# Per-token norm factors taken out of the routing rows and out of the result of a streaming encoder step

## Chip, cores, metric

One core of one Trainium2 chip. The metric is the device time of one execution in microseconds (us). Three executions of the kernel before took 1501.81, 1501.95 and 1503.29 us, median 1501.95.

## What is computed

One inference step of a two-layer encoder over T = 320 tokens (256 prompt, 64 sample) of width 1024, all in float32. Layer 0 is a pooling mixer, a dense SwiGLU (3584 wide) and a gated embedding; then a shared K/V projection; layer 1 is attention, a top-2-of-8 SwiGLU of experts and a gated embedding; a final RMSNorm gives the result. The two places of this case:

```python
h = _rmsnorm(x, g_ffn[i])                 # y = x * rsqrt(mean(x*x) + EPS) * g
logits = h @ w_router + b_router          # 8 experts
vals, idx = lax.top_k(logits, 2); gates = jax.nn.softmax(vals)
# every expert computes _swiglu(h) for the tokens that chose it, weighted by its gate
...
return _rmsnorm(x, g_final)               # the result, tokens in rows
```

## The kernel before

The program is written out by hand for each engine, with semaphores between them; nothing is reordered by a compiler. The residual lives transposed in SBUF: `xT` holds 8 chunks `c` of 128 channels by 320 tokens. Weights come from HBM in units of 1 MB: SyncE loads a unit into one of six `raw` slots, ScalarE rounds it to a high part (`hi`, L419), VectorE makes the low part (`lo`, L1102), and TensorE multiplies with three matmuls for each product (`mm3`, L692 is the line of all matmuls that go through `mm`). A plain float32 matmul through `mm` runs on TensorE as two passes, each a weight load and a matmul; a transpose is one pass.

**The norms** (L1109 to L1137, L431 to L436, L713): ScalarE squares each chunk of `xT`; VectorE adds the squares up; one matmul with `ones` (L715) sums over the partitions and so gives the sum for all 320 tokens in every partition; ScalarE takes the root of the 128x320 tile (L436) and VectorE its reciprocal (L1111). `scaled` (L1133) then makes eight chunks `hT = xT * g * rstd`.

**Routing** (TensorE L948 to L1005, ScalarE L616 to L648, VectorE L1366 to L1462, POOL L384 to L394). After the last output projection matmul TensorE does the norm matmul, three of eight `embed` products (the per-layer embedding, nothing to do with routing), the logits with `wr` as weights and `hT` moving (8 expert rows by 320 tokens, L960), and, between transposes of `hT` to token rows (`rows`, L970), a transpose of the logits (L977) to tokens in partitions. The bias is added by ScalarE before that (L626). VectorE picks the top two (L1383 to L1401), waits for one small exponential of ScalarE (L631), makes gates, and POOL splits them in three parts. VectorE then makes a selection matrix `Pm` for the first expert (L1422); TensorE turns it into slot numbers (`slot_info`); VectorE makes the row index `ix` (L1436). ScalarE meanwhile copies the token rows from PSUM to `hrow` in six halves (L635), and SyncE stores them to `rows_dram` in three blocks (L291). POOL waits for the index and for all three stores and gathers the 128 rows of the first expert with an indirect DMA (L382); TensorE transposes them back (`gather`, L992), but only after the eighth `embed` has been copied out (L1004); ScalarE and VectorE split them (L641, L1107); the first expert matmul follows. SyncE's queue waits for the gathered rows too (L292) before it goes on to load weights.

**Experts.** Eight turns, each of 42 units, whose order is fixed in `SEQ`.

**The end** (`gate_phase(1, ...)` and after). For each chunk VectorE scales a gate product, ScalarE takes its sigmoid, VectorE multiplies and adds to `xT`; the squares of `xT` follow two chunks later. Then the norm, `scaled(G_FIN)` into `hT`, and four stores of two chunks each to `yT`, which the host transposes (L310 to L313):

```python
for c in range(0, KC, 2):
    sp.wait_ge(h_ready, KC + c + 2)
    sp.dma_start(yo[:, c:c + 2, :], hT[:, c:c + 2, :]).then_inc(y_stored, 16)
```

Of the kernel before, what the change touches and what calls it, by code (L numbers as in the profile page):

```python
# [21 lines left out]
ALU = mybir.AluOpType  # L22
# [3 lines left out]
P = 128  # L26
# [40 lines left out]
EBANK = (4, 5, 6, 0, 2, 3, 5, 6)  # L67
STATB = {1: 7, 2: 7, 3: 7, 4: 7, 5: 7, 6: 7}
# [7 lines left out]
def build(nc, A):  # L76
    ctx = ExitStack()
    with ctx:
# [28 lines left out]
        br = sb("br", [NE, 1])  # L107
        lgT = sb("lgT", [NE, T])
# [52 lines left out]

        def squared(k):
            return sq3 if k < 5 else hT
# [48 lines left out]
        lgT_done, lgT_ready = sem("lgT_done"), sem("lgT_ready")  # L212
# [9 lines left out]
            "y_ready", "y_summed", "y_back", "yT_done", "y_added", "stepped"))  # L222
        PT_ready, yh_ready, yl_ready, scat_done, gate_ready, gpart_ready = (sem(n) for n in (
# [5 lines left out]
        def _(sp):  # L229
# [80 lines left out]
            yo = A["yT"].rearrange("(k p) t -> p k t", p=P)  # L310
            for c in range(0, KC, 2):
                sp.wait_ge(h_ready, KC + c + 2)
                sp.dma_start(yo[:, c:c + 2, :], hT[:, c:c + 2, :]).then_inc(y_stored, 16)  # L313
            sp.wait_ge(pool_stored, 32)
            sp.wait_ge(kv_stored, 80)
            sp.wait_ge(y_stored, 64)
# [90 lines left out]
        def _(act):  # L407
# [29 lines left out]

            def high_g(s, g, k, c0=0, c1=KC):

                for c in range(c0, c1):  # L440
                    act.wait_ge(x_ready, KC * (k - 1) + (c | (k == 1)) + 1)
                    nc.scalar.activation(operand(Ah, s, c), xT[:, c, :], ACT.Copy, scale=vec[:, g, c:c + 1]).then_inc(hh_ready, 1)
# [71 lines left out]
            def gate_phase(layer, k, s, g, q, r, ahead):  # L514
# [12 lines left out]
                for c in range(KC):  # L527
# [6 lines left out]
                    if layer and c >= 2:  # L534
                        squares(k + 1, c - 2, c - 1)
                if layer:
                    squares(k + 1, KC - 2, KC)
                    table(ACT.Sqrt)
                    root(k + 1)
# [76 lines left out]
            for u in range(4):  # L616
                squares(4, 2 * u, 2 * u + 2)
                if u < 2:
                    hi(Q_O + u + 4)
            root(4)  # L620
            table(ACT.Exp)
            for n in range(3):
                embedding(1, Q_EMB, n)
            act.wait_ge(small_loaded, 48)
            act.wait_ge(lgT_done, 1)
            nc.scalar.activation(lgT[:, :], PS[0:NE, 0, 0:T], ACT.Identity, bias=br[:, :]).then_inc(lgT_ready, 1)  # L626

            for n in range(6):
                if n == 3:
                    act.wait_ge(top_ready, 1)  # L630
                    nc.scalar.activation(rt[:, :, 1], rt[:, :, 0], ACT.Exp).then_inc(gexp_ready, 1)  # L631
                act.wait_ge(hrow_done, n + 1)
                t, half = n // 2, n % 2
                r = TS if t == 2 else P
                nc.scalar.activation(hrow[0:r, t, 512 * half:512 * half + 512], PS[0:r, 2 + n, :], ACT.Copy).then_inc(hrow_ready, 1)  # L635
# [8 lines left out]
            for n in range(3, KC):  # L644
# [45 lines left out]
        def _(pe):  # L690
# [22 lines left out]
            def norm(k):  # L713
                pe.wait_ge(sum_ready, k)
                mm(PS[:, STATB[k], 0:T], ones[:, :], squared(k)[:, 0, :], True, True).then_inc(stat_done, 1)  # L715

# [96 lines left out]
            def embed(layer, q, ns):  # L813
# [4 lines left out]
                for n in ns:  # L818
# [4 lines left out]
                    elif n >= 6:  # L823
                        pe.wait_ge(eple_ready, KC + n - 4)
# [4 lines left out]
            def gate_phase(layer, k, s, q, r):  # L829
# [14 lines left out]
                if layer:  # L844
                    pe.wait_ge(gsc_ready, KC * 2)
                    norm(k + 1)
# [100 lines left out]
            outputs(KC - 1)  # L947
            for u in range(4):  # L948
# [5 lines left out]
            norm(4)  # L954
            embed(1, Q_EMB, range(3))

            pe.wait_ge(small_loaded, 48)
            for k in range(KC):
                pe.wait_ge(h_ready, k + 1)
                last = mm(PS[0:NE, 0, 0:T], wr[:, k, :], hT[:, k, :], k == 0, k == KC - 1)  # L960
            last.then_inc(lgT_done, 1)

            def rows(n):

                t, half = n // 2, n % 2
                r = TS if t == 2 else P
                if n == 2:
                    pe.wait_ge(eple_ready, KC + 3)
                for q in range(4):
                    last = nc.tensor.transpose(PS[0:r, 2 + n, P * q:P * q + P], hT[:, 4 * half + q, P * t:P * t + r], ident[:, :])  # L970
                last.then_inc(hrow_done, 1)

            rows(0)
            pe.wait_ge(lgT_ready, 1)
            for t in range(3):
                n = TS if t == 2 else P
                last = nc.tensor.transpose(PS[0:n, 1, NE * t:NE * t + NE], lgT[:, P * t:P * t + n], ident[0:NE, 0:NE])  # L977
            last.then_inc(lg_done, 1)
            for n in range(1, 6):
                rows(n)  # L980
# [18 lines left out]

            pe.wait_ge(P_ready, 1)  # L1000
            slot_info()
            pe.wait_ge(hrow_ready, 6)
            embed(1, Q_EMB, range(3, KC))
# [84 lines left out]
        def _(v):  # L1088
# [43 lines left out]

            def scaled(g):  # L1133

                for c in range(KC):
                    nc.vector.scalar_tensor_tensor(out=hT[:, c, :], in0=xT[:, c, :], scalar=vec[:, g, c:c + 1], in1=rstd[:, :],  # L1136
                                                   op0=ALU.mult, op1=ALU.mult).then_inc(h_ready, 1)  # L1137
# [240 lines left out]
            norm(4)  # L1378
            scaled(G_FFN1)

            v.wait_ge(consts, NCONST + 2)
            v.wait_ge(lg_done, 1)
            nc.vector.tensor_copy(lg[:, 0:2, :], PS[:, 1, 0:2 * NE].rearrange("p (t e) -> p t e", t=2))  # L1383
            link(nc.vector.tensor_copy(lg[0:TS, 2, :], PS[0:TS, 1, 2 * NE:3 * NE]))
# [142 lines left out]
            norm(6)  # L1527
# [85 lines left out]
```

## Time and profile before

| | us |
|---|---|
| median of three executions | 1501.95 |
| the profiled execution | 1503.93 |
| its span on the core | 1502.2 |
| end of the last output projection matmul | 471.7 |
| start of the first expert matmul | 497.69 |
| start of the first store of the result | 1496.62 |

The profile is one execution, shown as the program's instructions on each engine: PE is TensorE's matmuls and PEld its weight loads, DVE is VectorE, ACT is ScalarE, POOL is GpSimd, SP is SyncE (SPq is its queue of DMA issues). Times are from the start of the span. TensorE is busy for 97% of the span, VectorE 81%, ScalarE 67%. The chain of waits follows the work back from the last instruction to what released each step; "issue" in it is time in which an engine waited for nothing that the profile shows. A timeline row gives start, length, engine, line, operation, tiles and count; a row of several instructions gives their total. "PEclk" is the granted share of TensorE's full clock (2.4 GHz).

### The profile page before, as it was taken

What the parts mean: (1) busy time and instruction counts of PE and PEld (TensorE: products, weight loads), DVE (VectorE), ACT (ScalarE), POOL (GpSimd) and SP (SyncE); (2) the same over time, 40 slices, a digit from 0 to 9 for tenths busy, and PEclk for the clock granted to TensorE, in tenths of its full rate; (3) what the DMA queues carried; (4) which work ended last, traced back from release to release, by engine and by line L of the source; (5) the groups of instructions that cost most, each with busy time, mean ns of one, the idle gap of its engine ahead of it and who ended that gap; (6) DMA issues with size and microseconds to landing.
All of it is one profiled execution on the core that took longest, in us unless ns stands there. A gap on an engine that the chain in (4) does not pass through costs nothing.

```text
span 1502.2 us, 23058 instructions
## 1 busy us (share of the span) xinstructions
PE 1457.0 (97%) x7942; PEld 1277.2 (85%) x7942; DVE 1209.7 (81%) x1448; ACT 1007.1 (67%) x1271; POOL 34.9 (2%) x62
## 2 busy tenths in 40 slices
PE   5999999999998999999999999999999999999996
PEld 5999999999977888888888888888888888888776
DVE  6645455458876799999989999899989999999886
ACT  4433334346684777877877877777787787787673
POOL 2000000000000000000000000000000000000000
PEclk9999999999999999999999999999999999999998
DMA  9443343435502899999999999999999999999941
GB/s 350 143 168 140 140 169 141 145 144 189 173 39 95 300 377 386 364 389 387 363 395 385 353 404 375 375 390 374 371 399 369 390 377 377 391 364 405 363 159 36
DMA packets 66820, 437.59 MB, mean 291 GB/s; under 512 B 8484, under 2 KB 12196, under 8 KB 15697
## 3 DMA queue, kind: packets, MB, share of 16 engines
q1 hardware_dynamic: 63584, 426.77, 73.6%
q0 software_dynamic: 2768, 9.89, 2.5%
q8 instruction: 31, 0.51, 0.1%
q10 hardware_dynamic: 416, 0.26, 0.1%
q14 instruction: 21, 0.16, 0.0%
HBM read 428.11 MB, written 8.77 MB: 291 GB/s over the span
## 4 chain that ended last, share of the span: by engine, by line
PE 91%; DVE 5%; ACT 1%; issue 1%; DMA 1%; SPq 0%; POOL 0%; DVEq 0%; ACTq 0%
PE PS L692 89%; PE PS L1027 2%; DVE s_Sl L1102 1%; DMA s_raw<-in_w_trunk 1%; PE PS L992 0%; DVE s_rstd L1111 0%; DVE s_Al L1115 0%; ACT s_Sh L419 0%; DVE s_hT L1136 0%; DVE s_st L1331 0%; DVE s_G L1273 0%; DVE s_Al L1107 0%; DVE s_G L1346 0%; PE PS L1052 0%; DVE s_G L1268 0%
## 5 line engine op out<-in xcount | busy, mean ns | idle before, releaser
L1102 DVE TENSOR_TENSOR s_Sl<-s_raw,s_Sh 128x1024 fp32r<-128x1024 f32 x798 | 938.6, 1220 | 130.2 <-ACT s_Sh L419 127.4
L419 ACT ACTIVATE s_Sh<-s_raw 128x1024 fp32r<-128x1024 f32 x798 | 800.0, 1052 | 223.6 <-PE PS L692 222.8
L692 PE MATMUL PS<-s_Sh,s_Ah 128*128 128x512 f32 x1344 | 529.6, 394 | 1.2 <-DVE s_Al L1107 1.2
L692 PE MATMUL PS<-s_Sh,s_Al 128*128 128x512 f32 x1344 | 523.9, 390 | 0.0
L692 PE MATMUL PS<-s_Sl,s_Ah 128*128 128x512 f32 x1344 | 523.3, 389 | 0.0
L692 PE MATMUL PS<-s_Ah,s_Sh 128*128 128x320 f32 x1008 | 316.6, 314 | 9.6 <-DVE s_xT L1184 4.5
L692 PE MATMUL PS<-s_Al,s_Sh 128*128 128x320 f32 x1008 | 313.5, 311 | 0.0
L692 PE MATMUL PS<-s_Ah,s_Sl 128*128 128x320 f32 x1008 | 313.3, 311 | 0.0
L692 PEld LDWEIGHTS PS<-s_Sh,s_Al 128*128 128x128 f32 x1344 | 252.2, 188 | 53.1
L692 PEld LDWEIGHTS PS<-s_Sh,s_Ah 128*128 128x128 f32 x1344 | 252.4, 188 | 52.2 <-issue 1.4
L692 PEld LDWEIGHTS PS<-s_Sl,s_Ah 128*128 128x128 f32 x1344 | 252.6, 188 | 50.6
L692 PEld LDWEIGHTS PS<-s_Ah,s_Sh 128*128 128x128 f32 x1008 | 190.9, 189 | 13.6 <-issue 7.7
L692 PEld LDWEIGHTS PS<-s_Al,s_Sh 128*128 128x128 f32 x1008 | 191.0, 190 | 0.4
L692 PEld LDWEIGHTS PS<-s_Ah,s_Sl 128*128 128x128 f32 x1008 | 191.0, 189 | 0.0
L1107 DVE TENSOR_TENSOR s_Al<-PS,s_Ah 128x512 fp32r<-128x512 f32 (+1 forms) x88 | 55.2, 646 | 10.1 <-ACT s_Ah L641 4.6
L468 ACT ACTIVATE s_sq<-s_sq 128x640 f32<-128x640 f32 x14 | 10.3, 739 | 75.0 <-DVE s_sq L1206 63.7
L661 ACT ACTIVATE s_G<-PS 128x512 f32<-128x512 f32 x56 | 33.5, 598 | 36.4 <-PE PS L692 36.4
L1107 DVE TENSOR_TENSOR s_Al<-s_G,s_Ah 128x640 fp32r<-128x640 f32 x14 | 11.5, 824 | 41.6 <-ACT s_Ah L472 41.6
L1206 DVE TENSOR_TENSOR s_sq<-PS,s_rstd 128x640 f32<-128x640 f32 x14 | 11.5, 823 | 41.3 <-PE PS L692 41.3
L472 ACT ACTIVATE s_Ah<-s_G 128x640 fp32r (+1 forms) x14 | 10.2, 738 | 51.3 <-PE PS L692 47.0
L1475 DVE TENSOR_TENSOR s_G<-s_G,PS 128x512 f32<-128x512 f32 x56 | 38.0, 679 | 0.0
L1027 PEld LDWEIGHTS PS<-s_ident,s_G 128*128 128x128 f32 x224 | 27.8, 141 | 7.4 <-DVE s_G L1475 0.5
(189 smaller groups left out, 576.0 us busy)
## 6 DMA issues: line engine op xcount, KB each, us to landing
s_raw<-in_w_moe SPq DMA_DIRECT2D x336, 1024.0 KB, 6.1
s_raw<-in_w_trunk SPq DMA_DIRECT2D x63, 1024.0 KB, 4.8
y_dram<-s_G POOLq DMA_DIRECT2D x3, 512.0 KB, 4.0
s_xT<-in_xT SPq DMA_DIRECT2D x2, 640.0 KB, 12.2
out_yT<-s_hT SPq DMA_DIRECT2D x4, 320.0 KB, 2.4
s_G<-in_x_rows SPq DMA_DIRECT2D x2, 512.0 KB, 5.8
rows_dram<-s_G SPq DMA_DIRECT2D x2, 512.0 KB, 2.8
s_G<-y_dram SPq DMA_DIRECT2D x2, 512.0 KB, 7.4
```

Of the source, the lines that this page charges most:

```text
L419: nc.scalar.activation(Sh[:, q % NSPL, o:o + UNIT // 2], raw[:, q % NRAW, o:o + UNIT // 2], ACT.Copy).then_inc(hi_ready, 1)
L468: nc.scalar.activation(sg, gmt, ACT.Silu).then_inc(silu_done, 2)
L472: nc.scalar.activation(view(Ah, o, 2 * T), src, ACT.Copy).then_inc(gh_ready, 1)
L661: nc.scalar.activation(sgm[:, b % 2, :], PS[:, 2 + 2 * (b % 2), :], ACT.Silu).then_inc(msilu_done, 1)
L692: return nc.tensor.matmul(out, w, m, start=start, stop=stop, **kw)
L1027: done = nc.tensor.transpose(PS[:, 0, P * q:P * q + P], gum[:, b % 2, P * q:P * q + P], ident[:, :])
L1102: last = nc.vector.tensor_tensor(Sl[:, q % NSPL, o:o + UNIT // 2], raw[:, q % NRAW, o:o + UNIT // 2], Sh[:, q % NSPL, o:o + UNIT // 2].bit ...
L1107: return nc.vector.tensor_tensor(out, x, high.bitcast(F32), ALU.subtract).then_inc(done, 1)
L1206: nc.vector.tensor_tensor(gmt, PS[:, bank:bank + 2, 0:T], rstd2, ALU.mult).then_inc(gm_ready, 1)
L1475: nc.vector.tensor_tensor(gum[:, b % 2, :], sgm[:, b % 2, :], PS[:, 3 + 2 * (b % 2), :], ALU.mult).then_inc(gum_ready, 1)
```

## The change

Routing no longer waits for `hT = xT * g * rstd`. ScalarE writes `xT * g` chunk by chunk behind the squares (`weighted`), and TensorE transposes those unscaled rows and multiplies them with the router weights; now the unscaled rows are the weights and `wr` moves (128x8), so that the logits come out with tokens in partitions. The sum of squares is taken by three matmuls with one moving column (`norm_columns`), so that root and reciprocal are 128x1 columns (`stdc`, `rsc`). The factor is applied to each token, that is to each partition: by VectorE to the logits, together with the bias, and by ScalarE while it copies the rows out of PSUM. The `embed` products move behind the row transposes, and their copies on ScalarE behind the row copies. PSUM banks are dealt out anew. At the end the same is done with `xw = xT * g`: 24 transposes to rows, then ScalarE copies the first 512 columns and VectorE the last 512 of each token block with the factor, and SyncE stores three blocks of rows; the host no longer transposes. The diff, with the lines that only declare semaphores left out and indentation shortened:

```diff
@@ -64,8 +64,9 @@
-EBANK = (4, 5, 6, 0, 2, 3, 5, 6)
-STATB = {1: 7, 2: 7, 3: 7, 4: 7, 5: 7, 6: 7}
+EBANK = (4, 0, 5, 2, 6, 3, 4, 0)
+LBANK = (7, 1, 7)
+STATB = {1: 7, 2: 7, 3: 7, 4: 1, 5: 7, 6: 7}
...
@@ -104,8 +105,8 @@
-br = sb("br", [NE, 1])
-lgT = sb("lgT", [NE, T])
+br = sb("br", [P, NE])
+stdc, rsc = sb("stdc", [P, 3]), sb("rsc", [P, 3])
...
@@ -159,6 +160,8 @@
+xw, yrows = view(G, 4 * T, KC * T, KC), view(G, 12 * T, 3 * D, 3)
...
@@ -307,13 +310,14 @@
-    yo = A["yT"].rearrange("(k p) t -> p k t", p=P)
-    for c in range(0, KC, 2):
-        sp.wait_ge(h_ready, KC + c + 2)
-        sp.dma_start(yo[:, c:c + 2, :], hT[:, c:c + 2, :]).then_inc(y_stored, 16)
+    for t in range(3):
+        r = TS if t == 2 else P
+        sp.wait_ge(yfirst_ready, t + 1)
+        sp.wait_ge(ysecond_ready, t + 1)
+        sp.dma_start(A["y"][P * t:P * t + r, :], yrows[0:r, t, :]).then_inc(y_stored, 16)
-    sp.wait_ge(y_stored, 64)
+    sp.wait_ge(y_stored, 48)
...
@@ -435,6 +439,17 @@
+    def root_columns(k):
+        act.wait_ge(stat_done, k + 1)
+        nc.scalar.activation(stdc[:, 0:2], PS[:, STATB[k], 0:2], ACT.Sqrt, bias=eps[:, :], scale=1.0 / D)
+        nc.scalar.activation(stdc[0:TS, 2:3], PS[0:TS, STATB[k], 2:3], ACT.Sqrt, bias=eps[0:TS, :], scale=1.0 / D).then_inc(std_ready, 1)
+    def weighted(g, k, c0, c1):
+        out = hT if k == 4 else xw
+        for c in range(c0, c1):
+            act.wait_ge(x_ready, KC * (k - 1) + c + 1)
+            nc.scalar.activation(out[:, c, :], xT[:, c, :], ACT.Copy, scale=vec[:, g, c:c + 1]).then_inc(h_ready, 1)
...
@@ -533,10 +548,18 @@
                 squares(k + 1, c - 2, c - 1)
+                weighted(G_FIN, k + 1, c - 2, c - 1)
         if layer:
-            squares(k + 1, KC - 2, KC)
+            for c in (KC - 2, KC - 1):
+                squares(k + 1, c, c + 1)
+                weighted(G_FIN, k + 1, c, c + 1)
             table(ACT.Sqrt)
-            root(k + 1)
+            root_columns(k + 1)
+            act.wait_ge(rs_ready, 2)
+            for t in range(3):
+                r = TS if t == 2 else P
+                act.wait_ge(hrow_done, 7 + t)
+                nc.scalar.activation(yrows[0:r, t, 0:512], PS[0:r, t, :], ACT.Copy, scale=rsc[0:r, t:t + 1]).then_inc(yfirst_ready, 1)
...
@@ -614,25 +637,23 @@
     for u in range(4):
-        squares(4, 2 * u, 2 * u + 2)
+        for c in (2 * u, 2 * u + 1):
+            squares(4, c, c + 1)
+            weighted(G_FFN1, 4, c, c + 1)
         if u < 2:
             hi(Q_O + u + 4)
-    root(4)
+    root_columns(4)
     table(ACT.Exp)
-    for n in range(3):
-        embedding(1, Q_EMB, n)
-    act.wait_ge(small_loaded, 48)
-    act.wait_ge(lgT_done, 1)
-    nc.scalar.activation(lgT[:, :], PS[0:NE, 0, 0:T], ACT.Identity, bias=br[:, :]).then_inc(lgT_ready, 1)
+    act.wait_ge(rs_ready, 1)
     for n in range(6):
+        t, half = n // 2, n % 2
+        r = TS if t == 2 else P
+        act.wait_ge(hrow_done, 4 + t if half else t + 1)
+        nc.scalar.activation(hrow[0:r, t, 512 * half:512 * half + 512], PS[0:r, EBANK[n], :], ACT.Copy,
+                             scale=rsc[0:r, t:t + 1]).then_inc(hrow_ready, 1)
         if n == 3:
             act.wait_ge(top_ready, 1)
             nc.scalar.activation(rt[:, :, 1], rt[:, :, 0], ACT.Exp).then_inc(gexp_ready, 1)
-        act.wait_ge(hrow_done, n + 1)
-        t, half = n // 2, n % 2
-        r = TS if t == 2 else P
-        nc.scalar.activation(hrow[0:r, t, 512 * half:512 * half + 512], PS[0:r, 2 + n, :], ACT.Copy).then_inc(hrow_ready, 1)
...
@@ -641,7 +662,7 @@
     hi(Q_O + 6)
-    for n in range(3, KC):
+    for n in range(KC):
...
@@ -713,6 +734,13 @@
+    def norm_columns(k):
+        pe.wait_ge(sum_ready, k)
+        for t in range(3):
+            r = TS if t == 2 else P
+            last = mm(PS[0:r, STATB[k], t:t + 1], squared(k)[:, 0, P * t:P * t + r], ones[:, 0:1], True, True)
+        last.then_inc(stat_done, 1)
...
@@ -820,8 +848,10 @@
                 pe.wait_ge(x_ready, KC + n + 1)
-            elif n >= 6:
-                pe.wait_ge(eple_ready, KC + n - 4)
+            elif n < 6:
+                pe.wait_ge(hrow_ready, n + 1)
+            else:
+                pe.wait_ge(eple_ready, KC + n - 5)
...
@@ -842,8 +872,24 @@
         if layer:
+            def turned(t, c, bank):
+                r = TS if t == 2 else P
+                return nc.tensor.transpose(PS[0:r, bank, P * (c % 4):P * (c % 4) + P], xw[:, c, P * t:P * t + r], ident[:, :])
+            pe.wait_ge(h_ready, KC + 4)
+            for t in range(3):
+                for c in range(4):
+                    last = turned(t, c, t)
+                last.then_inc(hrow_done, 1)
+            pe.wait_ge(h_ready, KC + 7)
+            for t in range(3):
+                for c in range(4, 7):
+                    turned(t, c, 3 + t)
-            norm(k + 1)
+            norm_columns(k + 1)
+            pe.wait_ge(h_ready, KC + 8)
+            for t in range(3):
+                turned(t, 7, 3 + t).then_inc(hrow_done, 1)
...
@@ -945,39 +991,38 @@
+    def rows(half):
+        for t in range(3):
+            r = TS if t == 2 else P
+            for q in range(4):
+                last = nc.tensor.transpose(PS[0:r, EBANK[2 * t + half], P * q:P * q + P], hT[:, 4 * half + q, P * t:P * t + r], ident[:, :])
+            last.then_inc(hrow_done, 1)
+    def logits(k0, k1, blocks):
+        for k in range(k0, k1):
+            for t in blocks:
+                r = TS if t == 2 else P
+                last = mm(PS[0:r, LBANK[t], 8 + NE * t:8 + NE * t + NE], hT[:, k, P * t:P * t + r], wr[:, k, :], k == 0, k == KC - 1,
+                          skip_group_check=True)
+        return last
     for u in range(4):
-    norm(4)
-    embed(1, Q_EMB, range(3))
+    pe.wait_ge(h_ready, 4)
+    rows(0)
-    for k in range(KC):
-        pe.wait_ge(h_ready, k + 1)
-        last = mm(PS[0:NE, 0, 0:T], wr[:, k, :], hT[:, k, :], k == 0, k == KC - 1)
-    last.then_inc(lgT_done, 1)
-    def rows(n):
...
-        if n == 2:
-            pe.wait_ge(eple_ready, KC + 3)
-    rows(0)
-    pe.wait_ge(lgT_ready, 1)
-    for t in range(3):
-        n = TS if t == 2 else P
-        last = nc.tensor.transpose(PS[0:n, 1, NE * t:NE * t + NE], lgT[:, P * t:P * t + n], ident[0:NE, 0:NE])
-    last.then_inc(lg_done, 1)
-    for n in range(1, 6):
-        rows(n)
+    pe.wait_ge(h_ready, 6)
+    logits(0, 6, (0, 1))
+    pe.wait_ge(h_ready, KC)
+    logits(6, KC, (0, 1))
+    norm_columns(4)
+    logits(0, KC, (2,)).then_inc(lg_done, 1)
+    rows(1)
+    embed(1, Q_EMB, range(2))
...
@@ -997,10 +1042,10 @@
+    embed(1, Q_EMB, range(2, 4))
     slot_info()
-    pe.wait_ge(hrow_ready, 6)
-    embed(1, Q_EMB, range(3, KC))
+    embed(1, Q_EMB, range(4, KC))
...
@@ -1129,12 +1174,6 @@
-    def scaled(g):
-        for c in range(KC):
-            nc.vector.scalar_tensor_tensor(out=hT[:, c, :], in0=xT[:, c, :], scalar=vec[:, g, c:c + 1], in1=rstd[:, :],
-                                           op0=ALU.mult, op1=ALU.mult).then_inc(h_ready, 1)
...
@@ -1375,13 +1414,17 @@
     added(4, KC - 1)
-    norm(4)
-    scaled(G_FFN1)
+    v.wait_ge(std_ready, 5)
+    nc.vector.reciprocal(rsc[:, 0:2], stdc[:, 0:2])
+    link(nc.vector.reciprocal(rsc[0:TS, 2:3], stdc[0:TS, 2:3]))
+    v.sem_inc(rs_ready, 1)
     v.wait_ge(consts, NCONST + 2)
     v.wait_ge(lg_done, 1)
-    nc.vector.tensor_copy(lg[:, 0:2, :], PS[:, 1, 0:2 * NE].rearrange("p (t e) -> p t e", t=2))
-    link(nc.vector.tensor_copy(lg[0:TS, 2, :], PS[0:TS, 1, 2 * NE:3 * NE]))
+    for t in range(3):
+        r = TS if t == 2 else P
+        last = nc.vector.scalar_tensor_tensor(out=lg[0:r, t, :], in0=PS[0:r, LBANK[t], 8 + NE * t:8 + NE * t + NE], scalar=rsc[0:r, t:t + 1],
+                                              in1=br[0:r, :], op0=ALU.mult, op1=ALU.add)
+    link(last)
...
@@ -1524,8 +1567,14 @@
-    norm(6)
-    scaled(G_FIN)
+    v.wait_ge(std_ready, 7)
+    nc.vector.reciprocal(rsc[:, 0:2], stdc[:, 0:2])
+    link(nc.vector.reciprocal(rsc[0:TS, 2:3], stdc[0:TS, 2:3]))
+    v.sem_inc(rs_ready, 1)
+    for t in range(3):
+        r = TS if t == 2 else P
+        v.wait_ge(hrow_done, 10 + t)
+        nc.vector.tensor_scalar(yrows[0:r, t, 512:D], PS[0:r, 3 + t, :], rsc[0:r, t:t + 1], None, ALU.mult).then_inc(ysecond_ready, 1)
...
@@ -1578,7 +1627,7 @@
-"br": a["b_router"].T,
+"br": np.broadcast_to(a["b_router"][0], (P, NE)),
...
@@ -1590,7 +1639,7 @@
-    outs = {"yT": (D, T), "pool_prompt": (HIST, D), "pool_sample": (HIST, D), "kT_prompt": (256, 128), "kT_sample": (256, 128),
+    outs = {"y": (T, D), "pool_prompt": (HIST, D), "pool_sample": (HIST, D), "kT_prompt": (256, 128), "kT_sample": (256, 128),
```

## Rows read from the trace of the kernel before

**Rows 1.** The page, part 4: the chain that ended last, by engine, over the whole span.

```profile
PE 91%; DVE 5%; ACT 1%; issue 1%; DMA 1%; SPq 0%; POOL 0%; DVEq 0%; ACTq 0%
```

**Rows 2.** The chain of waits, 455 to 500 us: start us, length us, what, how many.

```profile
455.00 16.73 PE PS L692 x114
...
473.46 0.82 PE PS L692 x2
...
474.87 2.17 DVE s_rstd L1111
...
477.75 4.48 PE PS L692 x16
...
483.31 0.17 DVE s_lg L1383
...
485.46 0.09 DVE s_rt L1404
...
488.62 6.30 PE PS L692 x33
...
495.43 0.67 PE PS L992 x4
...
497.69 2.33 PE PS L692 x9
```

**Rows 3.** Timeline of ScalarE, 474 to 487 us: start us, length us, then idle before.

```profile
474.85 1.28 ACT L426 ACT_TABLE_LOAD   x1
...
484.80 0.21 ACT L631 ACTIVATE s_rt<-s_rt 128x3 f32<-128x3 f32 x1
```

**Rows 4.** Timeline of TensorE's weight loads in the same stretch.

```profile
473.46 0.30 PEld L692 LDWEIGHTS PS<-s_sq,s_ones 128*128 128x128 f32 x2 [2.01 <-DVE s_sq L1127]
...
482.89 0.23 PEld L977 LDWEIGHTS PS<-s_ident,s_lgT 8*128 8x128 f32 x3 [0.32 <-ACT s_lgT L626]
```

**Rows 5.** The page, part 5: weight loads by line; busy us, mean ns of one.

```profile
L692 PEld LDWEIGHTS PS<-s_Ah,s_Sh 128*128 128x128 f32 x1008 | 190.9, 189 | 13.6 <-issue 7.7
...
L1027 PEld LDWEIGHTS PS<-s_ident,s_G 128*128 128x128 f32 x224 | 27.8, 141 | 7.4 <-DVE s_G L1475 0.5
```

**Rows 6.** Timeline of TensorE's matmuls in the same stretch.

```profile
483.14 2.40 PE L970 MATMUL PS<-s_ident,s_hT 128*128 128x128 f32 x20
```

**Rows 7.** Timeline of POOL, 488 to 492 us: the first gather's issue.

```profile
490.53 1.08 POOL L382 DMA_INDIRECT s_G<-rows_dram,s_ix  x1 [2.84 <-DVE s_ix L1436]
```

**Rows 8.** DMA issues, 470 to 505 us: how many, KB each, us to landing.

```profile
rows_dram<-s_G SPq DMA_DIRECT2D x1, 256.0 KB, 3.1
s_G<-rows_dram,s_ix POOLq DMA_INDIRECT x1, 4.3
```

**Rows 9.** Windows: busy us of PE, PEld, DVE, ACT, POOL, then PEclk, DMA share, GB/s.

```profile
482.20:485.30 3.10, 3.02 (x28) 2.73 (x27) 1.78 (x17) 2.59 (x6) 0.00 (x0) 1.00 0.02 9
485.90:488.60 2.70, 0.00 (x0) 0.00 (x0) 1.61 (x12) 2.67 (x5) 0.91 (x4) 1.00 1.04 366
488.90:492.20 3.30, 3.30 (x14) 3.30 (x14) 3.13 (x10) 1.46 (x3) 1.08 (x1) 0.50 0.03 5
```

**Rows 10.** Timeline of ScalarE, 1451 to 1453 us: PSUM copied with a scale per partition.

```profile
1451.38 1.26 ACT L677 ACTIVATE s_Ah<-PS,s_gs 128x512 fp32r<-128x512 f32 x2 [0.79 <-PE PS L692]
```

**Rows 11.** The chain of waits at the end of the kernel, 1455 to 1503 us.

```profile
1492.83 0.54 ACT s_std L436
...
1493.39 2.16 DVE s_rstd L1111
...
1496.59 2.78 DVE s_hT L1136 x6
```

**Rows 12.** Timeline of ScalarE at the end: the last square.

```profile
1490.34 0.47 ACT L431 ACTIVATE s_hT<-s_xT 128x320 f32<-128x320 f32 x1 [0.98 <-DVE s_xT L1274]
```

**Rows 13.** Timeline of SyncE's queue at the end: the result's stores.

```profile
1496.62 3.15 SPq L313 DMA_DIRECT2D out_yT<-s_hT  x4
```

**Rows 14.** DMA issues, 1490 to 1503 us: how many, KB each, us to landing.

```profile
out_yT<-s_hT SPq DMA_DIRECT2D x4, 320.0 KB, 2.4
```

More of the change, by code:

```diff
@@ L211, in build @@
         pT_done, pT_ready, pv_done, oh_ready, ol_ready = sem("pT_done"), sem("pT_ready"), sem("pv_done"), sem("oh_ready"), sem("ol_ready")
-        lgT_done, lgT_ready = sem("lgT_done"), sem("lgT_ready")
         lg_done, top_ready, gexp_ready, sel_ready, pos_done, routed = (sem(n) for n in (
@@ L222, in build @@
             "y_ready", "y_summed", "y_back", "yT_done", "y_added", "stepped"))
+        rs_ready, yfirst_ready, ysecond_ready = sem("rs_ready"), sem("yfirst_ready"), sem("ysecond_ready")
         PT_ready, yh_ready, yl_ready, scat_done, gate_ready, gpart_ready = (sem(n) for n in (
@@ L953, in _ @@
                     dense(PS[:, 2 * (u % 2) + f, 0:T], wh, wl, f, Ah3, Al3, (ol_ready, 0)).then_inc(unit_done if f else half_done, 1)
-            norm(4)
-            embed(1, Q_EMB, range(3))
+            pe.wait_ge(h_ready, 4)
+            rows(0)
             pe.wait_ge(small_loaded, 48)
-            for k in range(KC):
-                pe.wait_ge(h_ready, k + 1)
-                last = mm(PS[0:NE, 0, 0:T], wr[:, k, :], hT[:, k, :], k == 0, k == KC - 1)
-            last.then_inc(lgT_done, 1)
-            def rows(n):
-                t, half = n // 2, n % 2
-                r = TS if t == 2 else P
-                if n == 2:
-                    pe.wait_ge(eple_ready, KC + 3)
-                for q in range(4):
-                    last = nc.tensor.transpose(PS[0:r, 2 + n, P * q:P * q + P], hT[:, 4 * half + q, P * t:P * t + r], ident[:, :])
-                last.then_inc(hrow_done, 1)
-            rows(0)
-            pe.wait_ge(lgT_ready, 1)
-            for t in range(3):
-                n = TS if t == 2 else P
-                last = nc.tensor.transpose(PS[0:n, 1, NE * t:NE * t + NE], lgT[:, P * t:P * t + n], ident[0:NE, 0:NE])
-            last.then_inc(lg_done, 1)
-            for n in range(1, 6):
-                rows(n)
+            pe.wait_ge(h_ready, 6)
[6 more added lines that the diff above has]
+            embed(1, Q_EMB, range(2))
             pe.wait_ge(sel_ready, 1)
@@ L1604 @@
     o = {name: np.asarray(r["out_" + name]) for name in outs}
-    y = o["yT"].T
+    y = o["y"]
     def keys(x):
```

## The prediction

> **What bounds the kernel now.** I read the chain of waits over the whole span first: TensorE holds 91% of it [rows 1], so only stretches in which TensorE stands still or does something else than weight products can give time back. There are two that the change touches.
>
> The first is **routing**. The last output projection matmul ends at 471.7 us and the first expert matmul starts at 497.69 [rows 2]: 26 us. The chain shows what fills them: the norm matmul at 473.46, root, a reciprocal of 2.17 us on a full 128x320 tile, the logits (16 passes, 4.48 us), then at 483.31 the logits arrive on VectorE, and a run of small operations leads to the selection matrix, to `slot_info` at 488.62, and to the gathered rows [rows 2]. The last link is nearly a tie. POOL issues the gather at 490.53 and it lands 4.3 us later, at 494.8 [rows 7, 8]; TensorE starts to transpose the gathered rows only at 495.43, because `embed` products fill 488.62 to 494.9 and their last copy is waited for [rows 2]. So a shorter chain gains only as far as both get earlier.
>
> The second is the **end**: root at 1492.83, reciprocal 2.16 us, eight `scaled` operations to 1499.4 [rows 11], and four stores issued from 1496.62 over 3.15 us, each landing in 2.4 us [rows 13, 14]. The last issue is at about 1499.4, so the last lands at about 1501.8.
>
> **Routing, step by step.** TensorE is free at 471.7 and the first four unscaled chunks are long there. Twelve transposes at 0.12 us (2.40 us for 20) [rows 6] end at 473.1. Then 16 logits matmuls of two passes, with 128x128 weights and 8 columns moving. No such pass exists before. Its cost is bounded from below by the loads of a transpose: three of 128 columns in 0.23 us [rows 4], each 0.14 [rows 5], so 0.05 apart. The nearest row is of the same kind, a two-pass float32 matmul with 128x128 weights: two loads in 0.30 us [rows 4], each 0.19 [rows 5], so 0.11 apart. The bound above is that nothing overlaps, 0.4 (a rival, below). I take 0.11, the same kind: 32 passes are 3.5 us, to 476.6. The sum of squares arrived on TensorE at 473.46 [rows 2], so it is not waited for; it is now queued behind these passes. Its six passes (two of 64 columns) take 0.6 us and 0.2 to drain: 477.4, where before it was done at 474.3 [rows 2]. The change makes this step 3.1 us **later**.
>
> From there it gains. Two roots of a column take 0.3 us (a 128x3 operation takes 0.21 [rows 3]), to 477.7. The reciprocal of 2.17 us shrinks to 0.3 and the logits of 4.48 us are gone from behind it [rows 2]. The last 16 logits passes have half as many columns, 1.0 us, so the logits are with VectorE at 478.6, against 483.31: 4.7 us earlier.
>
> But a new wait stands behind it. ScalarE loads the exponential's table after the root: 1.28 us [rows 3] and its dummy 0.2, to 479.2. Before, that lay beside the reciprocal. Then it must copy four row halves before the exponential. A copy from PSUM with a scale per partition takes 1.26 us for two, that is 0.6 apart [rows 10]: 2.4 us, to 481.6, and the exponential 0.2: 481.8. Before, it ended at 485.0 [rows 3], and VectorE came to L1404 at its own pace at 485.46, 2.15 us behind the logits [rows 2]; now it is there at 480.8 and waits for ScalarE until 481.8. The chain from L1404 on is unchanged, so it comes 3.7 us earlier, and the gather lands at 491.1 instead of 494.8. The stores of the rows, which POOL also waits for, are issued by 482.9 and land 3.1 us later [rows 8], at 486.0, before the gather is issued at 486.8.
>
> `embed` does not decide any more. Four products run while TensorE waits for the selection and `slot_info`, four after 484.9. The 33 matmuls with the five late ones took 6.30 us [rows 2], 14 of them 3.3 us at half clock [rows 9]; the other 19 took 3.0, or 0.16 each. The 24 of four products take 3.8 us at that pace, to 488.7. ScalarE's eight copies follow its table load, two 1024-wide roundings and the last row copy; they end near 489. So TensorE starts on the gathered rows at 491.1 instead of 495.43: **4.3 us**. What is late next is the gather itself.
>
> Costed at nothing: the eight `weighted` operations on ScalarE in the output projection and eight in the last gate phase (0.5 to 0.6 us each [rows 10, 12]), since ScalarE waits for TensorE there; if it did not, its roundings would come later, and they run three units ahead. SyncE's queue waits for the gathered rows before it loads expert weights, as before, and moves with them. The gates, POOL's four operations and the larger bias load are unchanged in length or far from the path.
>
> **The end.** The last square starts at 1490.34 [rows 12]; the last `weighted` ends near 1491.3, and only then is the root's table loaded, 1.3 us and 0.2: 1492.8. TensorE has by then done 21 transposes beside the gate work, and the sum in three matmuls. Roots and reciprocals of columns, 0.6 us: 1493.4, where the wide reciprocal ended at 1495.55 [rows 11]. ScalarE and VectorE copy three blocks each, 0.6 us apart [rows 10], so stores go out at about 1494.2, 1494.8 and 1495.3; the last issue was at 1499.4. If the last lands in 3.1 us, like the third store of the routing rows [rows 8], the end is at 1498.4 and the gain 3.4 us. If the whole 1.3 MB need as long as now from first issue to last landing, 5.2 us [rows 13, 14], it is at 1499.4 and the gain 2.4. I take the middle, **2.9 us**.
>
> **Sum:** 4.3 + 2.9 = 7.2 us. The profiled execution of 1503.93 us would be 1496.7; it lies 2.0 above the median, so against the median of 1501.95 I forecast **1494.7 us**.
>
> **The rivals.**
> - *TensorE's clock falls where it did not.* In the trace the grant stays at 1.00 over 3.1 us in which TensorE does transposes nearly alone, and through the 2.7 idle us after 485.9; then it is 0.50 for 3.3 us [rows 9]. The new kernel has matmuls with 8 columns from 473.1 to 478, where the old one streamed 320, and TensorE rests from 488.7 until the gathered rows at 491.1 and again for 1.3 us before the first expert matmul. A fall costs half of 3.3 us, 1.7, if it lies on busy time. One fall gives 1496.4, both 1498.1. The Trainium skill (TensorE: Matmul & The Clock Gate, Part 4: PE-mode transpose) says that transposes do not count as busy time for the clock; by that rule both falls are expected and the sum is the 1498.1. The trace speaks against it, since the grant held through the transposes. Chance 0.22.
> - *Slower: weight loads don't run under the short matmuls.* If each narrow pass pays its load of 0.19 us [rows 5] and then a matmul of some 0.2, it costs 0.4 instead of 0.11, and 38 passes stand ahead of the norm: 11 us on the path, 1505.7. It decides from 0.11 + 7.2 / 38 = 0.30 us a pass. Against it: three such pairs had all weights in within 0.23 us [rows 4]. Chance 0.06.
> - *The loads are cheap.* At 0.05 us a pass the norm comes 2.2 us earlier and everything behind it: 1492.5. Chance 0.10.
> - *The earlier start is given back,* because the experts are fed by DMA, whose engines are nearly full there. Only the end's gain stays: 1499.0. Against it: SyncE's loads start with the gathered rows, so the stream moves along. Chance 0.05.
> - *The rows of the result are no faster out,* the stores being bound by the transfer in a worse form. Only routing's gain stays: 1497.6. Chance 0.05.
>
> **How the numbers follow.** The forecast's case has 0.52, from 1493.3 to 1496 by the two unknowns, pass and store. The range reaches to the cheap loads below and to both clock falls above with 0.4 for the stores: 1492.0 to 1498.5; it leaves out the slower case, the given-back case and edges. A measurement can tell about 0.2%, 3.0 us, from no change. Faster by more: 0.52 + 0.22 + 0.10 + 0.05 less 0.01 for the edge at 1498.9, so 0.88. Within it: the given-back case and that edge, 0.06. Slower: 0.06.
>
> **What would show it.** Right: norm's last pass near 477, logits on VectorE near 478.6; VectorE idle behind L1401 for ScalarE's exponential, some 1 us; the gathered rows' transposes released by the indirect DMA and not by a copy; first expert matmul near 493.4; first store of the result near 1494.2, last landing before 1499.4. Wrong: logits passes 0.3 us apart; a PEclk of 0.50 in the expert stretch or between 474 and 480; the expert turns longer than before; TensorE's `embed` still the releaser of the gather's transposes.

## The result and the profile after

Twenty executions of each kernel give a median of 1500.16 us against 1502.4 us before: ratio 0.9983, 95% interval 0.9978 to 0.9989, that is 1.7 to 3.3 us faster. Forecast were 7.2 us. The profiled execution took 1500.85 us, its span 1499.1.

The chain of waits of the changed kernel through routing (start us, length us, what, how many):

```profile
471.32 1.31 PE PS L998 x12
472.63 6.40 PE PS L713 x54
479.04 2.75 PE PS L998 x12
481.79 4.41 PE PS L713 x36
...
486.23 0.16 DVE s_sn L1476
...
487.63 4.25 DMA s_G<-rows_dram,s_ix
...
492.02 0.64 PE PS L1037 x4
...
494.25 5.80 PE PS L713 x13
```

Root, reciprocal and the 4.48 us of logits [rows 2] are gone from the chain, and the gathered rows' transposes start when the indirect DMA lands, as the prediction said. But TensorE holds the chain without a break from 471.32 to 486.2, and two of its pieces are long: 6.40 us for logits and norm, 2.75 us for twelve transposes whose like had just taken 1.31. TensorE's matmuls in that stretch (timeline, idle left out where there is none):

```profile
472.47 3.71 PE L713 MATMUL PS<-s_wr,s_hT 128*128 128x8 f32 x32
476.03 1.29 PE L713 MATMUL PS<-s_ones,s_sq 128*128 128x1 f32 x6
477.18 1.85 PE L713 MATMUL PS<-s_wr,s_hT 128*64 128x8 f32 x16
478.97 2.82 PE L998 MATMUL PS<-s_ident,s_hT 128*128 128x128 f32 x12
```

32 passes of the logits take 3.71 us, 0.11 each, as costed. Then the norm's six take 1.29 us, the 16 half-width passes 1.85 and the twelve transposes 2.82. At the full clock such six took 0.81 (e5, below), 16 half-width passes 0.06 apart are 1.0 (e9, with 64 columns moving), and the first twelve transposes took 1.31 on the chain: together nearly 3 us less. The windows say why (busy us of PE, PEld, DVE, ACT, POOL, then PEclk, DMA share, GB/s):

```profile
472.60:475.80 3.20, 3.20 (x32) 3.20 (x30) 0.42 (x1) 0.27 (x1) 0.00 (x0) 1.00 0.00 0
475.90:482.60 6.70, 6.70 (x40) 6.52 (x41) 2.84 (x23) 4.94 (x11) 0.00 (x0) 0.50 0.15 58
...
489.85:492.00 2.15, 0.00 (x0) 0.01 (x1) 0.00 (x0) 0.43 (x1) 0.00 (x0) 1.00 0.56 211
492.90:499.70 6.80, 5.63 (x15) 4.30 (x14) 3.65 (x4) 2.76 (x4) 0.00 (x0) 0.50 0.78 302
499.80:504.00 4.20, 4.20 (x20) 3.44 (x20) 2.36 (x2) 3.37 (x4) 0.00 (x0) 1.00 0.72 248
```

The granted clock is 0.50, 1.2 GHz, from 475.9 for 6.8 us, and again from 492.9 for 6.8 us, where it was 1.00 before but for 3.3 us around 490 [rows 9]. The second time it meets the experts: the first turn, from first expert matmul to first expert matmul, takes 121.3 us; the six after it, and all of before, take 118.6 to 118.7.

The waits of the routing stretch (who waited for whom, us, times, longest) and two rows of ScalarE's timeline:

```profile
PE PS L1037 <- DMA s_G<-rows_dram,s_ix: 2.2, 1, 2.2
...
DVE s_posm L1455 <- PE PS L713: 1.1, 1, 1.1
...
DVE s_rt L1447 <- ACT s_rt L656: 0.5, 1, 0.5
```

```profile
477.36 0.26 ACT L444 ACTIVATE s_stdc<-PS,s_eps 128x2 f32<-128x2 f32 x1 [4.49 <-PE PS L713]
...
481.85 0.21 ACT L656 ACTIVATE s_rt<-s_rt 128x3 f32<-128x3 f32 x1
```

The root starts at 477.36 and VectorE does wait for ScalarE's exponential, 0.5 us. It then waits 1.1 us more for TensorE, which has the position matmuls queued behind two `embed` products, and those behind everything that went at half clock.

At the end, the chain of waits, SyncE's queue and the DMA issues (how many, KB each, us to landing), against [rows 11 to 14]:

```profile
1490.44 1.28 ACT L430
...
1492.04 0.25 ACT s_stdc L445
...
1492.32 0.17 DVE s_rsc L1571
...
1492.69 0.75 DVE s_G L1577
```

```profile
1493.53 1.80 SPq L317 DMA_DIRECT2D out_y<-s_G  x3
```

```profile
out_y<-s_G SPq DMA_DIRECT2D x2, 512.0 KB, 3.0
out_y<-s_G SPq DMA_DIRECT2D x1, 256.0 KB, 3.8
```

To compare kernels whose profiled executions reach routing at different times, I cut each trace at four points of TensorE's timeline: the end of the last output projection matmul, the start of the first expert matmul, the start of the last expert matmul that multiplies two high parts, and the end of the last gate matmul. The stretches of a row are from one profile, the ratio is from all executions. Five profiles with the same routing order and the same length of the fall in it (changed, e2, e8, e10, e12) give 22.92 to 23.14 us for the first stretch, so a difference of 0.2 us there tells nothing. Between the last two all kernels take 37.0 us.

| kernel | projection to first expert | first to last expert matmul | end of gate matmuls to end of span | ratio to before (95%) |
|---|---|---|---|---|
| before | 25.97 | 952.74 | 14.78 | 1 |
| changed | 22.92 | 955.33 | 12.55 | 0.9983 (0.9978 to 0.9989) |
| e1 end only | 25.97 | 952.74 | 12.54 | 0.9976 (0.9967 to 0.9985) |
| e2 route only | 23.06 | 955.29 | 15.32 | 0.9995 (0.9986 to 1.0004) |
| e3 fill both rests | 24.54 | 952.76 | 12.54 | 0.9960 (0.9946 to 0.9973) |
| e4 norm first, interleaved | 25.63 | 955.66 | 12.52 | 0.9990 (0.9981 to 0.9999) |
| e5 norm first | 24.31 | 954.86 | 12.54 | 0.9996 (0.9987 to 1.0005) |
| e6 128 columns | 23.00 | 955.59 | 12.80 | 0.9978 (0.9969 to 0.9987) |
| e7 128 columns, both rests | 22.94 | 952.76 | 13.22 | 0.9967 (0.9955 to 0.9979) |
| e8 fill first rest | 23.02 | 952.76 | 12.54 | 0.9967 (0.9954 to 0.9979) |
| e9 64 columns, first rest | 22.12 | 952.77 | 12.80 | 0.9962 (0.9949 to 0.9976) |
| e10 small block first | 23.14 | 952.73 | 13.31 | 0.9964 (0.9952 to 0.9977) |
| e11 all | 22.02 | 952.76 | 13.59 | 0.9966 (0.9952 to 0.9979) |
| e12 changed again | 23.04 | 955.32 | 12.54 | 0.9984 (0.9975 to 0.9993) |

Before against changed: 3.05 us gained in routing, 2.59 lost in the experts, 2.23 gained at the end, 2.7 in all, inside the measured 1.7 to 3.3.

### The profile page after: what moved, and what is told of

It reads as the page before. It is cut to its first block, busy times and chain, and to the rows that moved or that the text cites. A ratio compares the mean times of both kernels' runs of the same rounds, so it can differ in the third digit from the quotient of the medians.

```text
span 1499.1 us, 23196 instructions
## 1 busy us (share of the span) xinstructions
PE 1464.3 (98%) x8003; PEld 1287.6 (86%) x8003; DVE 1201.0 (80%) x1438; ACT 1015.6 (68%) x1291; POOL 34.9 (2%) x62
## 4 chain that ended last, share of the span: by engine, by line
PE 92%; DVE 4%; ACT 1%; DMA 1%; issue 1%; SPq 0%; DVEq 0%; POOLq 0%; ACTq 0%
PE PS L713 89%; PE PS L1072 2%; DVE s_Sl L1147 1%; DMA s_raw<-in_w_trunk 1%; PE PS L1037 0%; DVE s_Al L1160 0%; ACT s_Sh L423 0%; DMA s_G<-rows_dram,s_ix 0%; PE PS L998 0%; DVE s_st L1370 0%; DVE s_G L1312 0%; DVE s_Al L1152 0%; DVE s_G L1385 0%; PE PS L1097 0%; DVE s_G L1307 0%
## 5 line engine op out<-in xcount | busy, mean ns | idle before, releaser
L487 ACT ACTIVATE s_Ah<-s_G 128x640 fp32r (+1 forms) x14 | 10.2, 739 | 51.3 <-PE PS L713 47.0
```

The lines of the kernel that those rows point to most:

```text
L487: nc.scalar.activation(view(Ah, o, 2 * T), src, ACT.Copy).then_inc(gh_ready, 1)
```

## The experiments

The theory after this reading: routing's gain is real but TensorE's clock falls twice in the new order of work, once under the narrow matmuls and once in the rest before the experts, and the second fall gives most of it back. Rival: the loss has another source (DMA, the end, chance of one execution) or the falls another trigger (the transposes).

**e1, e2: each half alone.** e1 is the kernel before with the end of the changed one, e2 the reverse; no line is new but the semaphore counts and the tiles that each half needs.

> The kernel before with the change at the end alone (result in rows); routing is that of before. Theory: the end's gain of about 2.3 us (from the last gate product to the end of the span) stands by itself: span about 2.3 us shorter, ratio to before 0.9985, first expert matmul at 497.7 as before, and a granted clock of 0.50 for no more than one stretch near 489. Rival (the gain of the end belongs to where the clock fell, not to the change): no gain alone, ratio 1.000.

> The kernel before with the routing change alone; the end is that of before. Theory (the clock takes routing's gain back): first expert matmul near 494.2, some 3.4 us earlier than before, then the clock at 0.50 for up to 6.8 us in the first expert turn, so that the last expert matmul comes under 1 us earlier and the ratio is 0.9995 to 1.000. Rival (the gain is lost at the end or to DMA): the first expert turn as long as before, ratio 0.998.

e1: the end takes 12.54 us instead of 14.78, a gain of 2.24 with routing untouched, ratio 0.9976. e2: the first expert matmul comes 2.9 us sooner behind the projection, the experts take 2.55 us longer, ratio 0.9995, whose interval holds 1. Its end took 15.32 us, 0.54 more than in the kernel before with the same code: the clock was at 0.50 from 1490.0 on, and the norm's two passes took 1.41 us instead of 0.89. So the end carries the result, and routing pays for nothing but its own clock fall.

**e3: matmuls in the rests.** Their product goes to a bank that nobody reads then.

```diff
+            def fill(n):
+                for _ in range(n):
+                    mm(PS[:, 7, 0:T], ones[:, :], iota[:, :], True, True)
...
             embed(1, Q_EMB, range(4, KC))
+            fill(4)
             pe.wait_ge(eple_ready, KC + 8)
             gather(1)
+            fill(2)
```

> The changed kernel with six matmuls of 320 columns more, whose product nobody reads, four while TensorE waits for the gathered rows and two while it waits for their split. Theory (TensorE's rest before the experts lets the clock fall): no 0.50 after 492, the first turn 3 us shorter than in the changed kernel, ratio to the changed kernel 0.998, to before 0.9965. Rival (the fall comes from elsewhere, as from the narrow passes at 472 to 479 or from the current of the expert matmuls): the clock at 0.50 after 492 all the same, no gain.

TensorE's timeline of e3 at the rests:

```profile
489.53 2.31 PE L713 MATMUL PS<-s_iota,s_ones 128*128 128x320 f32 x8
491.90 1.06 PE L1041 MATMUL PS<-s_ident,s_G 128*128 128x128 f32 x8
492.80 1.24 PE L713 MATMUL PS<-s_iota,s_ones 128*128 128x320 f32 x4
494.16 0.49 PE L713 MATMUL PS<-s_Sh,s_Ah 128*128 128x512 f32 x1
```

Eight passes fill the first rest, four the second, and they do not delay the work behind: the gathered rows landed at 491.77 and their transposes start 0.14 us later, as in the changed kernel. The eight turns are back at 952.76 us; the ratio is 0.996. The fall before the experts comes from the rest, and it cost 2.6 us (955.33 against 952.76). The stretch ahead is 1.6 us longer than in the changed kernel: in this execution the clock was at 0.50 from 473.4 on, when 25 of the 48 logits passes had started (32 in the changed kernel), and for 10.2 us instead of 6.8.

**e8: the first rest alone.** `fill(2)` is left out.

> The changed kernel with only the four unread matmuls while TensorE waits for the gathered rows, not the two after them. If the rest of some 2.3 us before the gathered rows is what lets the clock fall, the first turn is back at 118.7 us as with all six. If the two rests count together with the transposes between them, the clock falls in some executions and the first turn lies between 118.7 and 121.3 us.

Windows of e8:

```profile
476.90:483.70 6.80, 6.80 (x39) 6.63 (x40) 3.37 (x26) 6.26 (x12) 0.50 (x3) 0.50 0.27 107
490.00:494.60 4.60, 3.35 (x17) 2.16 (x16) 0.87 (x2) 1.94 (x4) 0.00 (x0) 1.00 0.26 98
494.70:501.50 6.80, 6.80 (x30) 5.62 (x31) 5.04 (x5) 4.45 (x6) 0.00 (x0) 1.00 0.89 339
```

The first fall is there, the second is not, though the rest of 1.2 us after the transposes is as in the changed kernel; 952.76 us. Filling the wait for the gathered rows was enough in this execution and in the profiles of e9, e10 and e11.

**e4, e5: the norm ahead of the logits.**

```diff
-LBANK = (7, 1, 7)
+LBANK = (7, 7, 7)
...
-            logits(0, 6, (0, 1))
-            pe.wait_ge(h_ready, KC)
-            logits(6, KC, (0, 1))
             norm_columns(4)
-            logits(0, KC, (2,)).then_inc(lg_done, 1)
+            pe.wait_ge(h_ready, KC)
+            logits(0, KC, (0,))
+            logits(0, KC, (1,))
+            logits(0, KC, (2,)).then_inc(lg_done, 1)
```

In e4 blocks 0 and 1 are summed in turns in the same bank, `logits(0, KC, (0, 1))`, and its result is not that of the reference; its times after routing are read with that in mind. e5 is block after block, as shown.

> The changed kernel with the three matmuls of the norm ahead of the logits matmuls and all logits in one PSUM bank. Theory (root, table load and row copies on ScalarE hold the chain): the roots start near 474.3 instead of 477.4, the exponential is no longer waited for behind ScalarE's copies, and the first expert matmul comes 2 to 3 us earlier than in the changed kernel, whatever the clock does after it. Rival (the logits themselves hold the chain): first expert matmul within 0.7 us of the changed kernel's.

> The changed kernel with the norm's three matmuls ahead of the logits matmuls, which go block after block into one PSUM bank. From the end of the last output projection matmul to the first expert matmul the changed kernel took 22.9 us. Theory (the narrow matmuls of the norm and the logits let TensorE's clock fall, and at half clock the logits and not the root hold the chain): 0.50 from 474 to 476 on for 6.8 us or more, and the stretch between 22.5 and 25.5 us. Rival (root, table load and row copies hold it): 20 to 21 us.

Both expectations of e4 were missed in the same way: no gain, 25.63 us, with the clock at 0.50 for 10.2 us from 473.7 on. e5 took 24.31, as its theory said. Its matmuls and the window behind them:

```profile
470.90 0.81 PE L713 MATMUL PS<-s_ones,s_sq 128*128 128x1 f32 x6 [0.44 <-DVE s_sq L1171]
471.64 6.57 PE L713 MATMUL PS<-s_wr,s_hT 128*128 128x8 f32 x48
```

```profile
474.20:480.80 6.60, 6.60 (x40) 6.41 (x40) 2.19 (x18) 1.55 (x4) 0.00 (x0) 0.50 0.01 2
```

The root started 3 us sooner behind the projection, but of the 48 passes of the logits 26 start after 474.1, when the granted clock is 0.50, and the 48 take 6.57 us; the logits now hold the chain.

**e6: the same order with wide matmuls.** The router weights are loaded three times side by side, so that 128 columns can move; only eight of the products are read.

```diff
-        wr = sb("wr", [P, KC, NE])
+        wr = sb("wr", [P, 3 * KC, NE])
...
-                    last = mm(PS[0:r, LBANK[t], 8 + NE * t:8 + NE * t + NE], hT[:, k, P * t:P * t + r], wr[:, k, :], k == 0, k == KC - 1,
+                    last = mm(PS[0:r, LBANK[t], P * t:P * t + P], hT[:, k, P * t:P * t + r], wr[:, k:k + 16, :], k == 0, k == KC - 1,
...
-                    last = mm(PS[0:r, STATB[k], t:t + 1], squared(k)[:, 0, P * t:P * t + r], ones[:, 0:1], True, True)
+                    last = mm(PS[0:r, STATB[k], P * t:P * t + P], squared(k)[:, 0, P * t:P * t + r], ones[:, :], True, True)
```

> Like the kernel before this one, but every matmul of the logits and of the routing norm has 128 moving columns instead of 8 or 1; the further columns are copies of the router weights and of ones, and nobody reads their products. At 0.11 us a pass the weight load already covers 128 columns. Theory (the clock follows what streams, and narrow passes let it fall): no 0.50 between 471 and the end of the logits, the logits with VectorE 8 us after the projection or sooner, the stretch 19 to 20.5 us. Rival (the clock falls because of the transposes): 0.50 from 474 to 476 all the same, the stretch as in the kernel before this one or longer. The fall before the experts stays: first turn 121 us.

Matmuls and windows of e6:

```profile
473.26 1.07 PE L714 MATMUL PS<-s_ones,s_sq 128*128 128x128 f32 x6 [0.44 <-DVE s_sq L1172]
474.26 5.73 PE L714 MATMUL PS<-s_wr,s_hT 128*128 128x128 f32 x48
```

```profile
474.20:480.00 5.80, 5.80 (x51) 5.45 (x50) 0.22 (x2) 2.47 (x5) 0.00 (x0) 1.00 0.00 0
...
493.90:500.60 6.70, 6.09 (x14) 4.79 (x15) 3.33 (x4) 2.60 (x4) 0.00 (x0) 0.50 0.80 322
```

```profile
DVE s_lg L1425 <- PE PS L714: 5.1, 1, 5.1
ACT s_G L653 <- PE PS L999: 3.7, 1, 3.7
...
PE PS L714 <- DVE s_tg L1466: 0.6, 1, 0.6
```

The first fall is gone: 48 passes in 5.73 us, 0.12 each, with 1.00 granted throughout, and the same 24 transposes stand before and behind them. The second fall is there as before (955.59 us). Sixteen times as many columns cost less time than the narrow ones did with their fall: 23.00 us against 24.31. But the stretch missed its forecast of 19 to 20.5 us and is that of the changed kernel (22.92). The waits above (who waited for whom, us, times, longest) say why. With the norm ahead and the half-width passes at 0.11 us, the logits reach VectorE 8.6 us behind the projection, in the changed kernel 7.8. And ScalarE's exponential stands behind four copies of row halves, the second of which needs the transposes that TensorE does behind the logits: ScalarE waits 3.7 us for them. The early root is lost in these two waits, 5.1 and 3.7 us. TensorE isn't what holds the chain behind them: it waits 0.6 us for the selection before the slot numbers. So the first fall costs 1.3 us in this order (e5 against e6), and the order itself gains nothing.

**e7: both.** e6 with the fills of e3.

> The last kernel with the six unread matmuls in TensorE's two rests as well (four while it waits for the gathered rows, two while it waits for their split). Theory: no 0.50 from 471 on until the end of the experts, the stretch 19 to 20.5 us, the eight turns 952.7 us; ratio to before 0.993 to 0.994. Rival: one of the two falls stays, ratio 0.995 to 0.997.

As the theory says for the clock, 1.00 from routing to the end of the experts, 952.76 us; the stretch 22.94 and the ratio 0.9967 miss, for the reason just given. The end is also longer than 12.54 us: the norm there has 128 columns too, which makes it 12.80 in e6 and e9, and in e7 the clock fell to 0.50 at 1488.5, during those matmuls, 13.22.

**e9: 64 columns**, `wr[:, k:k + 8, :]`, and the first fill only.

> Norm ahead of the logits, 64 moving columns in each logits matmul (128 in the norm's), and the four unread matmuls while TensorE waits for the gathered rows. Theory (a pass costs the longer of its load and its streaming, and enough streamed columns hold the clock): no 0.50 from 471 until after the experts; the last 16 passes 0.06 us instead of 0.12 each; logits with VectorE 7.3 us after the projection (8.6 with 128 columns); the stretch 21.5 to 22 us. Rival (64 columns are too few to hold the clock): 0.50 from 474 to 478 on, logits 9 us after the projection.

```profile
473.23 4.86 PE L714 MATMUL PS<-s_wr,s_hT 128*128 128x64 f32 x48
```

```profile
471.00:478.00 7.00, 6.56 (x62) 5.89 (x60) 1.19 (x5) 3.39 (x7) 0.00 (x0) 1.00 0.00 0
478.00:492.60 14.60, 12.47 (x91) 10.90 (x89) 8.59 (x46) 10.74 (x21) 1.99 (x5) 1.00 0.41 130
492.60:500.00 7.40, 7.40 (x33) 6.11 (x34) 5.12 (x6) 5.05 (x7) 0.00 (x0) 1.00 0.95 345
```

0.87 us less than e6 for the 48 passes, 16 of which have half the width, the clock at 1.00 over the whole stretch, 22.12 us where 21.5 to 22 was forecast; the logits reach VectorE 7.7 us behind the projection, forecast 7.3. Its ratio is 0.9962. Its interval overlaps those of e3, e7, e8, e10 and e11, so these six can't be put in order; all are faster than the kernel before, and the intervals of e3, e9 and e10 end below 0.9978, where that of the changed kernel begins.

**e10: the small block of the result first**, on top of e8: blocks in the order 2, 0, 1 in the last transposes, copies and stores.

> The changed kernel with the four unread matmuls (as in the fill_rest kernel) and the result's 64-row block copied and stored first instead of last. From the end of the last gate matmul to the end of the span the changed kernel took 12.55 us. Theory (the last store is slow because a 64-row block is left alone on the DMA queue at the end): 12.0 us. Rival (the stores are bound by their whole 1.3 MB from first issue to last landing, 5.2 us as before): 12.5 us again. The two unread matmuls behind the gathered rows' transposes are left out, so the first turn should be 118.8 us.

```profile
out_y<-s_G SPq DMA_DIRECT2D x2, 512.0 KB, 4.3
out_y<-s_G SPq DMA_DIRECT2D x1, 256.0 KB, 3.4
...
DMA to landing us min/median/max: 3.4/4.0/4.6
```

Both theories missed: the end takes 13.31 us, 0.8 longer. The three stores are issued at the same times behind the gate matmuls as in the changed kernel (7.0, 7.6 and 8.3 us). The 512 KB stores now land in 4.0 and 4.6 us (4.3 is their median) instead of 3.0, and the last landing comes 5.9 us behind the first issue, where it was 5.1. The clock is not the cause: e11 has the same 0.8 us against e9 (13.59 and 12.80), with 1.00 granted until TensorE was done. The changed kernel's order was the better one.

**e11: all of it**, with the row copies on ScalarE reordered.

> All of it: norm first, 64 moving columns, four unread matmuls, small block first, and ScalarE copies the three first row halves ahead of the second ones with the exponential behind the fourth copy. Expected: the stretch 21.2 to 21.8 us, turns 952.8 us, end 12.0 to 12.5 us; ratio to before 0.9955 to 0.9965, faster than every kernel so far.

Routing takes 22.02 us, where 21.2 to 21.8 was forecast, and that is not told from e9's 22.12 in single profiles. It carries e10's block order (end 13.59, forecast 12.0 to 12.5), and at 0.9966 it is no faster than e9. e9 is the version to keep. e11 less the block order wasn't run, nor e9 with one column in the norm at the end, which by the table would end some 0.26 us sooner.

**e12: the changed kernel again.**

> The changed kernel once more, beside the others of this call. Theory (the two clock falls belong to its order of work and not to one execution): 0.50 for 6.8 us or more behind the projection and again behind the first gather, first turn 121 us, ratio to before 0.998.

Both falls are there, 6.8 us each, from 474.2 and 491.3 on, 955.32 us, ratio 0.9984. Over all profiles: the first fall is in the eight with narrow routing matmuls (changed, e2, e3, e4, e5, e8, e10, e12) and in none of the four with wide ones; the long first turn is in the six with that rest unfilled and new routing (changed, e2, e4, e5, e6, e12) and in none of the six with it filled.

## Why the prediction was wrong, point by point

- **What bounds the kernel, and where it can give time:** right. The gains are in the two stretches named and nowhere else.
- **The cost of a narrow pass:** right. 0.11 us each at the full clock, 3.71 us for 32 against 3.5. (Of the three loads behind the lower bound of 0.05, one has 64 columns and not 128 [rows 4]; nothing rests on it.)
- **The norm later, the root at 477.7, a wait for ScalarE's exponential:** the wait is there but short, 0.5 us where 1.0 was forecast. The root started 6.0 us behind the projection, forecast 5.7 (477.4): the norm's six passes ran at half clock, 1.29 us. The logits reached VectorE 7.8 us behind it, forecast 6.9, the half-width passes being at half clock, 1.85 us for 1.0.
- **"`embed` does not decide any more":** failed in part. It no longer holds the gathered rows, which wait for their DMA as forecast. But two `embed` products stand ahead of the position matmuls, and VectorE waited 1.1 us for those. The gather was issued 16.3 us behind the projection instead of 15.1, and the first expert matmul came 1.2 us later than worked out: 3.05 us gained instead of 4.3. That wait goes with the first fall: in e6, e7 and e9, at the full clock and with the same two products ahead of the positions, VectorE does not wait for them, and in e5, at half clock, it waits 0.7 us. Whether the changed order at the full clock would gain the whole 4.3 was not run; e9, in another order, has 22.12, a gain of 3.85.
- **The clock:** the step that failed. The sum puts it at nothing. It stood as a rival with a chance of 0.22 and a price of 1.7 us a fall, 1498.1 for both; it was the case that came, both falls lasted 6.8 us, not 3.3, and the median was 1500.16. On the experts that cost 2.6 us (e3, e8 against the changed kernel), out of the 3.05 that routing gained. The first fall has a price only in another order, 1.3 us (e5 against e6). The row that I took as evidence against it [rows 9] showed transposes 128 columns wide; the new work was matmuls of 8 columns and one, and e5 against e6 shows that the width makes the difference for the first fall. For the second the evidence stood in the same rows: 2.7 us without a matmul, then 0.50 from 488.9 on. e1, with that routing, has it too (3.4 us from 488.1). I read the row as a grant that held through the rest, and so did not take a fall behind the new rest as the expected case. The Trainium skill (TensorE: Matmul & The Clock Gate, Part 4: PE-mode transpose) says that transposes do not count as TensorE's busy time in the way matmuls do. The two falls that I worked out from it came. The runs do not show its reason: e6 kept all transposes and lost the first fall, e8 kept the gathered rows' transposes and lost the second, so they are not enough for a fall by themselves; both runs widened or added matmuls, and none took the transposes away.
- **The end:** right in mechanism, mis-sized. The stores went out 2.2 us earlier, and from first issue to last landing they took 5.1 us (1493.53 to 1498.63), as they had before (1496.62 to 1501.70; I had reckoned 5.2). That is the lower of the two gains that I had named, 2.4. The middle between the bounds was the wrong choice, since the whole transfer and not the last store's landing decides; 2.23 us instead of 2.9 (e1: 2.24).
- **The sum:** 4.3 + 2.9 - 0 was forecast, 3.05 + 2.23 - 2.59 came. That is 4.5 us short, of which 2.6 the second fall, 1.2 the longer stretch, 0.7 the stores.
- **Given back to DMA; nothing gained at the end; loads not hidden:** none came. The turns after the first are as long as before.

## What to carry to other kernels

When a change shortens a wait of other engines, ask what TensorE does in the time that is left: an earlier chain can leave a longer rest ahead of dense matmuls (2.2 us here, where `embed` products had filled it), or put narrow work where wide work stood, and the next long stretch of matmuls then starts at half clock. Price a fall by the dense work that follows it, and try a few unread matmuls in the rest: here eight passes that nobody waits for gave back 2.6 us. Cost a burst of stores from first issue to last landing, not by the landing of one.

## What the runs showed that I had not expected

- At the full clock a matmul of two float32 passes with 128x128 weights costs 0.11 to 0.12 us a pass whether 8, 64 or 128 columns move (3.71 us for 32; 5.73 us for 48 with 128); with 64 weight columns and 64 moving it is 0.05 less (4.86 us for 48, 16 of them so).
- Unread matmuls can make a kernel faster: e8 has eight passes more than the changed kernel and is 0.9967 of before, against 0.9983. In the same rounds as e12, the changed kernel again (median 1500.53 us), e10 with these passes has 1497.75, though its end is 0.8 us longer.
- Routing starts at another time in each execution though the code before it is the same: the projection ended between 469.15 and 472.35 us in fourteen profiles. That is as much as the whole effect, so only the cut stretches could be compared from single profiles.
- The order of three stores moved the end by 0.8 us: 256 KB last, landing in 3.8 us, beat 512 KB last, landing in 4.6.
